# Diagonal blocks of a chunked solve: packed by VectorE into one dense tile, moved with one transfer each way

## The edit

VectorE packs the diagonal blocks of a chunk right behind its last gram (`pack`, a reduction over the four 16-column groups of each head, three of which are zero) into a tile of 128 partitions by 8 heads by 16, and one transfer stores it. After the solve one transfer brings such a tile back, and VectorE multiplies it with a mask into the four groups of every head (`unpack`). `unpack` stands behind `biases` and ahead of the transposes, and TensorE's merge waits for it. The first units of weights are issued behind the spread of chunk 1, later ones between the spread and the gather of chunks 4 and 6. On GpSimd the masks of a chunk stand behind the sixth of its 14 steps. The two tiles lie in the room of a constant that is no longer used by then.

```diff
-SPREAD = 16 * (P // BLOCK + 1)
+SPREAD = 2 * 16
...
+        np.arange(RN // BLOCK)[None, :] == s // BLOCK % (RN // BLOCK), ...
...
                         low.load(sp)
-                solve_blocks(sp, t, 0, raw_blocks, solved_blocks)
+                spread_blocks(sp, t, 0, raw_blocks)
+                gather_blocks(sp, t, 0, solved_blocks)
...
         self.spread, self.gathered, self.solving = sem("spread"), sem("gathered"), sem("solving")
+        self.packed, self.unpacked = sem("packed"), sem("unpacked")
+        self.raw_diag, self.solved_diag = (cums[:, n * P:(n + 1) * P].rearrange("p (h t) -> p h t", t=BLOCK) for n in range(2))
         self.set_grams()
...
-def diagonal_blocks(t, c, scratch):
-
-    for b in range(P // BLOCK):
-        col = b * BLOCK % RN
-        yield (t.p[c % HELD][b * BLOCK:(b + 1) * BLOCK, :, col:col + BLOCK],
-               scratch[c, b * RH:(b + 1) * RH, :].rearrange("h (s t) -> s h t", t=BLOCK))
+def by_rows(scratch, c):
+
+    return scratch[c].rearrange("(h b) (s t) -> (b s) h t", h=RH, t=BLOCK)
...
         pe.wait_ge(t.gram_dve, at(GRAM_DVE, "gram3", last_gram))
-        pe.wait_ge(t.gathered, SPREAD * (c + 1))
+        pe.wait_ge(t.unpacked, c + 1)
         for lv, width in enumerate(MERGES):
...
     for c in range(1, NC):
+        solve(nc, pool, t, c, slice(0, 6))
         merges(nc, pool, k, t, c)
-        solve(nc, pool, t, c)
+        solve(nc, pool, t, c, slice(6, None))
...
         tt(t.gm[c % HELD][:, 2 * n:2 * n + 2], grams[:, :, 0:RN + P], masks(const["grams"], 2), ALU.mult).then_inc(t.gram_dve, 1)
+        if n == RH // 2 - 1:
+            self.pack(c)
+
+    def pack(self, c):
+
+        nc, dve, t = self.nc, self.dve, self.t
+        dve.wait_ge(t.gram_dve, at(GRAM_DVE, "gram3", c))
+        if c:
+            dve.wait_ge(t.spread, SPREAD * (c - 1) + 16)
+        nc.vector.tensor_reduce(t.raw_diag[:, :, :], t.p[c % HELD].rearrange("p h (g t) -> p h t g", t=BLOCK),
+                                mybir.AxisListType.X, ALU.add).then_inc(t.packed, 1)
+
+    def unpack(self, c):
+
+        nc, dve, t = self.nc, self.dve, self.t
+        groups = RN // BLOCK
+        dve.wait_ge(t.gathered, SPREAD * (c + 1))
+        shape = [P, RH, groups, BLOCK]
+        nc.vector.tensor_tensor(t.p[c % HELD].rearrange("p h (g t) -> p h g t", t=BLOCK),
+                                t.solved_diag[:, :, :].unsqueeze(2).to_broadcast(shape),
+                                self.k.const["own_block"].unsqueeze(1).unsqueeze(3).to_broadcast(shape),
+                                ALU.mult).then_inc(t.unpacked, 1)
+        dve.wait_ge(t.unpacked, c + 1)
...
             keys.biases(nxt)
-        dve.wait_ge(t.gathered, SPREAD * (c + 1))
+        keys.unpack(c)
         for lv, width in enumerate(MERGES):
...
-def solve_blocks(sp, t, c, raw_blocks, solved_blocks):
+def spread_blocks(sp, t, c, raw_blocks):
     flat = t.small[:, :, :].rearrange("p s t -> p (s t)")
-    sp.wait_ge(t.gram_dve, at(GRAM_DVE, "gram3", c))
-    for inverse, small in diagonal_blocks(t, c, raw_blocks):
-        sp.dma_start(small, inverse).then_inc(t.spread, 16)
-    sp.wait_ge(t.spread, SPREAD * c + 16 * P // BLOCK)
+    sp.wait_ge(t.packed, c + 1)
+    sp.dma_start(by_rows(raw_blocks, c), t.raw_diag[:, :, :]).then_inc(t.spread, 16)
+    sp.wait_ge(t.spread, SPREAD * c + 16)
     sp.dma_start(flat, raw_blocks[c]).then_inc(t.spread, 16)
+
+
+def gather_blocks(sp, t, c, solved_blocks):
+
+    flat = t.small[:, :, :].rearrange("p s t -> p (s t)")
     sp.wait_ge(t.gram_pool, at(GRAM_POOL, "solved", c))
     sp.wait_ge(t.gathered, SPREAD * c + 16)
-    for inverse, small in diagonal_blocks(t, c, solved_blocks):
-        sp.dma_start(inverse, small).then_inc(t.gathered, 16)
+    if c:
+        sp.wait_ge(t.unpacked, c)
+    sp.dma_start(t.solved_diag[:, :, :], by_rows(solved_blocks, c)).then_inc(t.gathered, 16)
...
                 memory.load(sp)
-                ring.load(sp, 0, RING)
-                units = RING
+                units = 0
                 for c in range(1, NC):
-                    solve_blocks(sp, t, c, raw_blocks, solved_blocks)
-                    if c >= 3 and c % 2:
-                        ring.load(sp, units, units + 2)
-                        units += 2
+                    spread_blocks(sp, t, c, raw_blocks)
+                    more = RING if c == 1 else 2 if c % 2 == 0 and c > 2 else 0
+                    ring.load(sp, units, units + more)
+                    units += more
+                    gather_blocks(sp, t, c, solved_blocks)
                 ring.load(sp, units, MEM_PIECES // 2 + GLA_UNITS + RING)
```

More of the change, by code:

```diff
@@ L53 @@
 MERGES = (16, 32, 64)
-SPREAD = 16 * (P // BLOCK + 1)
+SPREAD = 2 * 16
 CUM = P + 1
-CONSTS = [("ident", P), ("ones", P), ("pair_ones", P), ("cums", 2 * P), ("up_incl", P), ("grams", RN + P), ("ident_64", RN)] + [
-    (f"merge{n}", RN) for n in MERGES[:-1]]
+CONSTS = [("ident", P), ("ones", P), ("pair_ones", P), ("up_incl", P), ("grams", RN + P), ("ident_64", RN)] + [
+    (f"merge{n}", RN) for n in MERGES[:-1]] + [("own_block", RN // BLOCK), ("cums", 2 * P)]
 G_COLS = 2 * GH * GK + 2 * GH * GV + RANK
@@ L102, in constants @@
     return np.concatenate([np.asarray(m, np.float32) for m in (
-        s == t, np.ones((P, P)), same(RN), (s <= t) * 1.0 - mid, (s < t) * 1.0 - mid, s <= t,
-        own((s < t) & same(BLOCK)), s < t, own(s == t), *(own((s > t) & same(2 * n) & ~same(n)) for n in MERGES[:-1]))], axis=1)
+        s == t, np.ones((P, P)), same(RN), s <= t,
+        own((s < t) & same(BLOCK)), s < t, own(s == t), *(own((s > t) & same(2 * n) & ~same(n)) for n in MERGES[:-1]),
+        np.arange(RN // BLOCK)[None, :] == s // BLOCK % (RN // BLOCK), (s <= t) * 1.0 - mid, (s < t) * 1.0 - mid)], axis=1)
 def tiles(nc, ctx, prefix, sems):
@@ L1121, with __init__ @@
 class RwkvTiles:
-    def __init__(self, nc, ctx, sems, z, low, shared, banks):
+    def __init__(self, nc, ctx, sems, z, low, shared, banks, cums):
         sb, _, sem = tiles(nc, ctx, "rwkv", sems)
@@ L2587, in block_kernel @@
             banks = keep.enter_context(nc.psum_tensor("banks", [P, 8, HALF], F32))
-            t = RwkvTiles(nc, mixers, sems, z, low, shared, banks)
+            t = RwkvTiles(nc, mixers, sems, z, low, shared, banks, k.const["cums"])
             with ExitStack() as gla_only:
```

## What the kernel has to compute

```python
def rwkv7_scan(r, w, k, v, a, b):
    """S_t = S_{t-1} diag(w_t) + (S_{t-1} a_t) b_t^T + v_t k_t^T ; y_t = S_t r_t."""
    def step(S, inp):
        r_t, w_t, k_t, v_t, a_t, b_t = inp
        sa = jnp.einsum('bhij,bhj->bhi', S, a_t)
        S = S * w_t[:, :, None, :] + sa[..., None] * b_t[:, :, None, :] + v_t[..., None] * k_t[:, :, None, :]
        return S, jnp.einsum('bhij,bhj->bhi', S, r_t)
    ...

def rwkv7_mixer(z, ...):
    ...
    y = rwkv7_scan(r_h, w_h, k_h, v_h, -kk, kk * a_h)      # 8 heads of 64
    ...

def hybrid_layer(x, mem, ...):
    ...
    o_gla = gla_mixer(z[..., :N_GLA_COLS], gla_wa2, gla_ba, gla_norm_g)
    o_rwkv = rwkv7_mixer(z[..., N_GLA_COLS:], ...)
    x = x + jnp.concatenate([o_gla, o_rwkv], axis=-1) @ w_out
    x = x + memory_cross_attention(rms_norm(x, norm_mem_x_g), rms_norm(mem, norm_mem_g), wq_mem, wkv_mem, wo_mem)
    x = x + swiglu_ffn(rms_norm(x, norm_ffn_g), w_gate_up, w_down)
    return x
```

## The kernel as it stood

| | before |
|---|---|
| median of 3 runs | 770.87 us (765.6 to 772.41) |
| profiled execution, slowest core (6) | 757.0 us span |
| spans of the 8 cores in it | 745.2 to 757.0 us |
| TensorE busy, VectorE, ScalarE, GpSimd | 694.7, 408.1, 350.6, 196.7 us |
| RWKV chunks on core 6 | about 288 to 586 us |
| core 6, wait ahead of the merge (line 1525) of chunks 3 and 6 | 1.24, 0.33 us |
| core 3, same wait at 471.45 us | 1.94 us, then the granted clock reads 0.81, 0.50 and 0.67 in three stretches of 5 us |
| core 5, same wait at 403.05 us | 1.36 us, then 0.50 for 10 us |
| core 3, same wait at 403.02 us; core 5 at 469.73 us | 1.17 us; 1.23 us; then 1.00 |

### One profiled run, no edit

One profiled execution on the slowest core, in us unless ns is written; L12 is line 12 of the kernel. 1 busy time (PEld: TensorE's weight loads), 2 busy tenths in 40 slices (PEclk: granted clock), 3 DMA queues, 4 the chain that ended last, 5 costly groups with the idle time before them and its releaser, 6 DMA issues. The chain is left out here.

```text
span 757.0 us, 14210 instructions; the slowest of 8 cores (745.2 to 757.0 us)
## 1 busy us (share of the span) xinstructions
PE 694.7 (92%) x6032; PEld 583.5 (77%) x6032; DVE 408.1 (54%) x512; ACT 350.6 (46%) x500; POOL 196.7 (26%) x326
## 2 busy tenths in 40 slices
PE   5899999999999987889999999998889788899995
PEld 4688898877778775768888788888787566688883
DVE  3440320133376475557676747743264754798884
ACT  4634221131363347544665636432142644687772
POOL 2522513221124380416262542625000000000000
PEclk9896999999999999859999979998579899999998
DMA  8314112101002107210104002210313991599980
GB/s 255 140 42 111 56 57 84 55 29 56 29 29 84 36 5 203 87 15 2 17 7 123 8 9 56 72 17 7 114 57 145 269 356 70 223 313 334 345 332 29
DMA packets 34225, 81.00 MB, mean 107 GB/s; under 512 B 20449, under 2 KB 21618, under 8 KB 27378
## 3 DMA queue, kind: packets, MB, share of 16 engines
q1 hardware_dynamic: 34162, 80.09, 32.6%
HBM read 78.50 MB, written 1.57 MB: 106 GB/s over the span
## 5 line engine op out<-in xcount | busy, mean ns | idle before, releaser
L422 PE MATMUL banks<-proj_h_hi,proj_w_hi 128*128 128x512 f32 (+2 forms) x344 | 131.1, 381 | 3.0 <-DVE proj_h_lo L760 3.0
L422 PE MATMUL banks<-proj_h_hi,proj_w_lo 128*128 128x512 f32 (+2 forms) x344 | 128.2, 373 | 0.0
L422 PE MATMUL banks<-proj_h_lo,proj_w_hi 128*128 128x512 f32 (+2 forms) x344 | 128.1, 372 | 0.0
L612 POOL TENSOR_TENSOR proj_w_lo<-proj_w,proj_w_hi 128x512 fp32r<-128x512 f32 x54 | 70.6, 1330 | 163.4 <-ACT proj_w_hi L472 163.2
L2453 DVE TENSOR_TENSOR tail_w_lo<-ring,tail_w_hi 128x2048 fp32r<-128x2048 f32 x43 | 97.7, 2288 | 20.8 <-ACT tail_w_hi L2371 20.7
L2371 ACT CAST tail_w_hi<-ring 128x2048 fp32r<-128x2048 f32 x43 | 81.8, 1911 | 24.3 <-PE banks L2251 17.9
L472 ACT CAST proj_w_hi<-proj_w 128x512 fp32r<-128x512 f32 x54 | 30.8, 618 | 114.9 <-PE banks L422 114.8
L422 PEld LDWEIGHTS banks<-proj_h_hi,proj_w_hi 128*128 128x128 f32 x344 | 68.5, 199 | 14.7 <-issue 4.0
L422 PEld LDWEIGHTS banks<-proj_h_hi,proj_w_lo 128*128 128x128 f32 x344 | 68.3, 198 | 11.0
L422 PEld LDWEIGHTS banks<-proj_h_lo,proj_w_hi 128*128 128x128 f32 x344 | 68.5, 199 | 10.3 <-issue 0.2
L1812 POOL TENSOR_TENSOR shared<-shared,consts 128x256 f32<-128x256 f32 x32 | 23.6, 772 | 111.3 <-PE banks L1525 111.3
(11 more groups left out here) (396 smaller groups left out, 1484.1 us busy)
## 6 DMA issues: line engine op xcount, KB each, us to landing
ring<-in_units SPq DMA_DIRECT2D x53, 1024.0 KB, 12.1
proj_w<-in_w_in SPq DMA_DIRECT2D x27, 512.0 KB, 3.7
z_rwkv<-in_x SPq DMA_DIRECT2D x8, 512.0 KB, 11.1
consts<-in_consts SPq DMA_DIRECT2D x1, 512.0 KB, 12.8
shared<-raw_blocks SPq DMA_DIRECT2D x8, 64.0 KB, 2.1
solved_blocks<-shared SPq DMA_DIRECT2D x8, 64.0 KB, 1.9
rwkv_hu_wt<-in_mem SPq DMA_DIRECT2D x1, 512.0 KB, 5.5
rwkv_abk<-in_mem SPq DMA_DIRECT2D x1, 512.0 KB, 6.9
```

The costliest lines, as they stand in the source:

```text
L422: mm = nc.tensor.matmul(bank[:, u, h, 0:width], a[:, u, kt, :], b[:, kt, cols], start=(kt == 0 and m == 0), stop=(kt == KD - 1 and m == 2))
L612: nc.gpsimd.tensor_tensor(w_lo[:, n % 2, ks], w[:, n % RAW, ks], w_hi[:, n % 2, ks].bitcast(F32), ALU.subtract).then_inc(w_split, 1)
```

## Expected

It took TensorE as the busiest engine in the RWKV chunks. Net 5 us of waits plus 14 us of clock, less 2 to 3, were given as 13 to 16 us slower: 784 us, range 766 to 796.

## Measured

| | before | after |
|---|---|---|
| median of the runs (4 each) | 770.55 us | 777.89 us |
| lowest to highest | 765.6 to 772.41 | 775.63 to 780.0 |
| profiled execution, slowest core | 757.0 us span (core 6) | 775.2 us span (core 5) |
| start of the tail stage, mean of 8 cores | 581.4 us | 592.2 us |
| the same, earliest and latest core | 575.9, 586.3 us | 590.2, 594.3 us |

The account below looks back on a forecast made before the run.

Parts of the forecast that it names:

- 5 us of waits: TensorE's merges, all chunks: 8 us of waiting added, 3.4 us saved in the last chunk, net 5 us.
- 11 to 12 us of clock: TensorE's clock in the RWKV chunks: 14 us lost to added falls, less 2 to 3 us at the end.
- The step on the wait: TensorE's merge waits for the unpack behind both bias adds: about 2.1 us in every chunk from 1 to 6.
- The step that failed in size: TensorE's clock behind the 2.1 us waits: falls in about four chunks more, 3 to 4 us each, 14 us.
- 2 to 3 us at the end: End of the chunks: the clock comes back sooner, taking 2 to 3 us off the 14 us.
- The sum: Whole kernel: net 5 us of waits and the clock's 14 less 2 to 3, given as 13 to 16 us slower.
- The last chunk's wait: Merge of the last chunk: no next chunk to prepare, so its 3.44 us wait on core 6 goes.
- The pack: VectorE in a chunk: packing falls into its 1.28 us of idle time and costs nothing.

## Review

### Why the prediction was right in its direction and too high in its size

- **The main cause.** The change made TensorE's merge of a chunk wait for an unpack that VectorE runs behind the biases, and the biases can't start before TensorE's own logits end. From then on VectorE has two adds and the unpack to do, 0.69, 0.68 and 0.68 us, and TensorE stands still for 2.02 us in each of chunks 1 to 5, on every core (one wait was 2.10 us). With the unpack moved ahead of the biases and nothing else changed, the waits were gone, a chunk took 30.55 us instead of 34.11, and the kernel took 0.9892 times the time of the one before (0.9818 to 0.9966). With such a wait put into the kernel before, and none of the change's other parts, it took 1.0216 times as long (1.0134 to 1.0297). So the order on VectorE makes the loss; the packing, the single transfers and the work on VectorE don't.
- **Where the time went.** The forecast was 5 us of waits and 11 to 12 us of clock, net. Between the first merge and the tail, on the mean of the 8 cores in the two profiles:

| | before | after | more |
|---|---|---|---|
| start of the first merge | 294.8 us | 297.8 us | 3.0 us |
| TensorE idle from there to the tail | 18.5 us | 22.5 us | 4.0 us |
| TensorE busy from there to the tail | 268.1 us | 272.0 us | 3.8 us |
| start of the tail | 581.4 us | 592.2 us | 10.8 us |

  So 7.0 us came as standing still and 3.8 as busy time, the same matmuls at a lower clock.

- **The step on the wait held in its mechanism.** It was forecast at about 2.1 us in chunks 1 to 6 and measured 2.02 in chunks 1 to 5. In chunk 6 it was 1.10 us: the biases belong to the chunk two ahead, and I had given that chunk biases that it doesn't have. In chunk 0, put at about 1 us, the merge waited 3.63. TensorE has no earlier chunk to work on ahead of its logits there, so when they ended VectorE was still at the roots, whose reciprocal alone takes 1.75 us, with both adds and the unpack behind it; with the unpack first that wait was 0.2 us.
- **The step that failed in size is the clock.** It was forecast as four more falls at 3 to 4 us each, 14 us together, less 2 to 3 us at the end. The falls came, on every core behind the 2.02 us waits of chunks 2 to 5, but the lower level lasted about 3.4 us and raised TensorE's busy time from 30.3 to 31.8 us: 1.5 us each, 6 us together. I had priced them by the long fall before, which cost 4.3 us (34.60 against 30.3 us), and by waits of 1.36 and 1.94 us on two other cores that were followed by about 10 us at the lower level. Three cores of the same trace had short falls behind waits of 1.63, 1.70 and 2.06 us, with 31.8 us of busy time, and I had not used them. Nor are the 6 us all new: from the merge of chunk 2 to that of chunk 6 TensorE was busy for 123.4 us with the unpack first, 127.4 in the kernel before and 129.4 in the kernel after (means of 8 cores), so the change added 2.0 us there and the kernel before had paid 4.0 already. The 2 to 3 us at the end did not come: from the merge of chunk 6 to the tail core 6 was busy for 74.0 us before and 73.9 after. What sets the length of a fall stays open; waits of 1.36 and 1.94 us had long ones and 1.63, 1.70, 2.02 and 2.06 us short ones. With idle matmuls in the wait the clock stayed at 1.00 and a chunk took 33.33 us instead of 34.11, though the merge then began 0.75 us later still. The Trainium skill, TensorE: Matmul & The Clock Gate, section "HAM oscillation — how this bites in real kernels", tells of a loop that waits in every turn and so pays for the lower clock in every turn; the traces agree, chunk after chunk. The waits of that loop last some 3 to 5 us; here 2.02 us were enough.
- **The sum did not give the forecast.** The prediction's own terms, 5 us and 14 less 2 to 3, make 16 to 17 us, where it said 13 to 16 and put the time 13 us above the kernel before; measured were 7.3. It also counted chunk 5 as 1.8 us more, where core 6 had waited for nothing before and 2.1 was meant. That the time fell into the range owes something to these slips and to its width: on core 6, for which the sum was made, the tail began only 5.55 us later.
- **The gains were there.** The last chunk's wait, 3.44 us on core 6 before, was forecast to go; after, it was 0 on that core and 0 to 1.3 us on all. And with the order mended the kernel is about 1% faster than before, so the change's other parts give something: 5 to 7 us at the start of the tail on the mean core. The moved weights and masks alone gave none of it (1.0041 times the kernel before, 1.0002 to 1.008), so the gain comes with the packing and the single transfers; these were not tried without the moved weights and masks.
- **The pack was to cost nothing.** It took 1.02 us and fitted into VectorE's 1.28 us of idle time in chunks 2 to 5, of which 0.30 us was left, and into a longer one in chunk 1. In chunk 6 it is a part of the 1.10 us wait.
- **The cores differ, and I summed on one.** On the mean core the tail began 10.8 us later (581.4 to 592.2), on the latest core 8.0 us later (586.3 to 594.3), on core 6 5.55 us later. Before, waits and falls of the clock hit some cores and not others; the new wait hits all alike. I had summed on the core that was the slowest before, which had a long fall already, and not asked how the others were. That this is why the time rose by 7.3 us and not by 10.8 is not shown: the cores lay 10 us apart at the start of the tail before and 4 us apart after, but 11 us apart in a second profile of the same kernel, and in a second comparison it took about 12 us more than the kernel before (two runs).

### What to carry to other kernels

When a cheaper transfer needs a compute operation to finish it, place that operation by when its data arrive, not by where the old wait stood: here the blocks of chunk 3 were called for at 396.4 us and such a transfer took 2.4 us to land, so they were back some 11 us ahead of the merge, and the unpack could run in front of work that waits for another engine. An engine that others wait for must not have, between their last result and their release, more than the work that needs that result. Price a fall of the clock by the busy time that a stretch gains over the same work at the upper level, on more than one core, and take off the falls that the kernel had before; and where the slowest core counts, compare all cores and not only the slowest one.

### What was not expected of the hardware

- A VectorE operation of 1.22 us took 4.02 us when four GpSimd products of 128x256, 2.77 us together, began 0.16 us behind its start (the kernel before with the masks in the middle of the solve). In the kernel after the same group met another VectorE operation: 1.34 us instead of 0.43. The Trainium skill, SBUF — State Buffer, section "Terms", says that VectorE and GpSimd take turns at a port pair by an exclusive lock, and that the one without it is blocked rather than slowed. The lengths agree with that: 4.02 us less 1.22 are 2.80, as long as the group took. That VectorE's record begins before the group's is not explained, and no run here tells the lock from another form of contention.
- A small transfer landed late with big ones issued right behind it. In the last chunk after, the solved blocks (64 KB) were called for at 531.55 us and two units of 1 MB at 531.96; VectorE had the blocks only at 539.90, on core 5, where the median of such transfers was 2.4 us from issue to landing:

```profile
531.55 0.37 SPq L2090 DMA_DIRECT2D consts<-solved_blocks  x1
531.96 1.05 SPq L2165 DMA_DIRECT2D ring<-in_units  x2
```

```profile
539.90 0.69 DVE L1937 TENSOR_TENSOR rwkv_gm<-consts 128x512 f32<-128x512 f32 x1 [6.26 <-DMA consts<-solved_blocks]
```

  The last chunk's wait was 0 to 1.3 us. Issuing the units later was not tried, so that they are the reason is not shown.
- The reduction that packs 512 elements a partition took 1.02 us, a product over as many (the unpack) 0.68 us.
